# Attention masks as a product on VectorE instead of matmuls on TensorE

## The edit

The two identity matmuls of each unit go, and each score matmul now writes its own 128 columns outright. VectorE multiplies the probabilities in SBUF, in place, by a table of zeros and ones, one instruction per head, as the first thing of its step t; TensorE's values wait for this product instead of the exponential. All operands of the product are bfloat16.

```diff
@@ pe_scores
-        for w in bk.due("pe", *emptied, ("ident", l), ("masks", l), *[(n, l, p, tb) for n in ("q", "k") for tb in range(NTB)]):
+        for w in bk.due("pe", *emptied, *[(n, l, p, tb) for n in ("q", "k") for tb in range(NTB)]):
             pe.wait_ge(*w)
-        wd = unit_width(u)
         parts = unit_parts(u)
-        for hh in range(2):
-            pe.matmul(ps[b + hh][:, 0:wd], IDENT, MSK[:, pat // 2, 0:wd], start=True, stop=False)
         for j, (keys, queries) in enumerate(parts):
             for hh in range(2):
-                mm = pe.matmul(ps[b + hh][:, 128 * j:128 * j + 128], KT[rows(hh), p, keys], QT[rows(hh), p, queries], start=False,
-                               stop=j == len(parts) - 1)
+                mm = pe.matmul(ps[b + hh][:, 128 * j:128 * j + 128], KT[rows(hh), p, keys], QT[rows(hh), p, queries], start=True, stop=True)
@@ pe_values
-            for w in bk.due("pe", *emptied, ("v_in", l, p, 2), *[("pexp", l, v) for v in range(20 * p, 20 * p + 4)]):
+            for w in bk.due("pe", *emptied, ("v_in", l, p, 2), *[("masked", l, v) for v in range(20 * p, 20 * p + 4)]):
...
-        for w in bk.due("pe", ("v_in", l, p, pat), ("pexp", l, t)):
+        for w in bk.due("pe", ("v_in", l, p, pat), ("masked", l, t)):
@@ dve_mix
         for t in range(NU + 5):
+            if t < NU:
+                dve_mask(dve, l, t)
             if t - 2 in LAST:
...
+    def dve_mask(dve, l, t):
+        u = UNITS[t]
+        wd = unit_width(u)
+        dst, _ = p_tile(l, u)
+        for w in bk.due("dve", ("pexp", l, t), ("masks", l)):
+            dve.wait_ge(*w)
+        for hh in range(2):
+            ins = dve.tensor_tensor(out=dst[:, hh, 0:wd], in0=dst[:, hh, 0:wd], in1=MSK[:, u[1] // 2, 0:wd], op=ALU.mult)
+        ins.then_inc(*bk.hit("pmask", ("masked", l, t)))
@@ _host_tables
-    m_same = np.where(q >= k, 0.0, -2.0 ** 20).astype(np.float32)
-    m_next = np.where(q <= k, 0.0, -2.0 ** 20).astype(np.float32)
+    m_same = (q >= k).astype(np.float32)
+    m_next = (q <= k).astype(np.float32)
```

More of the change, by code:

```diff
@@ L36 @@
               "y", "ynorm", "ws0", "ws1", "ws2", "ws3", "wv", "gw", "csn0", "csn1", "ones_v", "rope", "q", "k", "vs", "vd0", "vd1",
-              "vr0", "vr1", "vr2", "vr3", "vr4", "pexp", "o_out", "rinv", "attn", "diag", "glu_s", "glu", "conv", "ln", "silu",
+              "vr0", "vr1", "vr2", "vr3", "vr4", "pexp", "pmask", "o_out", "rinv", "attn", "diag", "glu_s", "glu", "conv", "ln", "silu",
               "bx", "bg", "lam", "lamv", "u", "ub", "gate", "decay", "beta", "lru", "memx", "memn", "km", "vm", "qm", "pm",
```

## The computation

```python
DILATED_PATTERNS = ((128, 1), (512, 4), (2048, 16))     # (window, dilation)

s = jnp.einsum('bnqrhd,bnkrhd->bnrhqk', qb, kk).astype(jnp.float32) * (Dh ** -0.5)
...
rel = qi - ki + n
mask = (rel >= 0) & (rel <= n) & (blk_start + ki - n >= 0)
s = jnp.where(mask[None, :, None, None], s, -jnp.inf)
m = jnp.max(s, axis=-1, keepdims=True)
p = jnp.exp(s - m)
den = jnp.sum(p, axis=-1, keepdims=True)
o = jnp.einsum('bnrhqk,bnkrhd->bnqrhd', (p / den).astype(v.dtype), vv)
```

## Where the time went without the edit

| | us |
|---|---|
| time, median of 3 runs | 2542.31 |
| lowest and highest | 2535.49 to 2652.11 |
| the profiled execution, its time | 2529.97 |
| the profiled execution, span of the slowest core | 2528.1 |
| TensorE matmuls busy | 2282.3 (90%) |
| VectorE busy | 1239.3 (49%) |
| ScalarE busy | 1211.7 (48%) |
| GpSimd busy | 559.4 (22%) |
| mask matmuls (L604), 320 in both layers, summed durations | 93.2 in the page's largest group |

### One profiled run, no edit

How to read it: one execution, slowest core, us unless ns; L and a number is a source line. 1 busy time by engine, 2 the same in 40 slices (tenths; PEclk the granted TensorE clock), 3 DMA queues, 4 the chain that set the end, 5 groups by cost and what they waited for, 6 DMA issues and landing times.

```text
span 2528.1 us, 34844 instructions; the slowest of 8 cores (2518.4 to 2528.1 us)
## 1 busy us (share of the span) xinstructions
PE 2282.3 (90%) x12704; PEld 1073.6 (42%) x12704; DVE 1239.3 (49%) x1271; ACT 1211.7 (48%) x1581; POOL 559.4 (22%) x696
## 2 busy tenths in 40 slices
PE   2998988898899999999999899989789999998895
PEld 0443544445334444444444344544434344443342
DVE  2443154334354971698155324433543398429932
ACT  1121687864565551445213038877555556334331
POOL 1134000011002451345111710000101044214420
PEclk8999999999999999999999999999999999999998
DMA  8445311356224565356466351116624256435633
GB/s 190 82 87 104 71 39 33 120 97 100 36 41 68 74 92 74 66 102 120 75 108 124 68 121 39 38 37 164 90 40 67 42 71 91 74 54 99 117 59 95
DMA packets 132131, 206.85 MB, mean 82 GB/s; under 512 B 52608, under 2 KB 59008, under 8 KB 131968
## 3 DMA queue, kind: packets, MB, share of 16 engines
q0 software_dynamic: 76768, 130.91, 35.7%
q1 hardware_dynamic: 55200, 73.73, 9.1%
HBM read 312.41 MB, written 23.07 MB: 133 GB/s over the span
## 4 chain that ended last, share of the span: by engine, by line
PE 65%; ACT 9%; issue 9%; DVE 9%; DMA 5%; POOL 3%; DVEq 0%; ACTq 0%; POOLq 0%
PE psum L322 28%; PE psum L1164 12%; PE psum L311 11%; POOL DGS L518 3%; DMA WS<-w_in 3%; PE psum L669 2%; PE psum L607 2%; PE psum L636 2%; PE psum L207 1%; PE psum L410 1%; PE psum L604 1%; DVE UU L1216 1%; DVE GT L1216 1%; PE psum L219 1%; DVE XA L294 1%
## 5 line engine op out<-in xcount | busy, mean ns | idle before, releaser
L322 PE MATMUL psum<-HB,WS 128*128 128x512 bf16 x1664 | 369.0, 381 | 24.9 <-DVE UU L1213 18.6
L322 PE MATMUL psum<-HA,WS 128*128 128x512 bf16 x1664 | 365.0, 379 | 3.3 <-DVE GT L1220 1.9
L1164 PE MATMUL psum<-G,WD 128*128 128x512 bf16 x1408 | 308.5, 379 | 0.0
L361 ACT ACTIVATE SQY<-psum 128x1024 bf16<-128x1024 f32 x96 | 98.3, 1024 | 368.4 <-PE psum L1164 251.1
L1257 POOL TENSOR_TENSOR G<-GT,UU 128x1024 bf16<-128x1024 f32 x88 | 219.8, 2498 | 206.0 <-ACT GT L1189 89.9
L322 PEld LDWEIGHTS psum<-HB,WS 128*128 128x128 bf16 x1664 | 162.1, 98 | 228.0 <-issue 38.1
L322 PEld LDWEIGHTS psum<-HA,WS 128*128 128x128 bf16 x1664 | 161.8, 98 | 199.2 <-issue 5.2
L1164 PEld LDWEIGHTS psum<-G,WD 128*128 128x128 bf16 x1408 | 137.8, 98 | 166.1
L492 DVE TENSOR_TENSOR RT<-psum,CSN 128x512 f32<-128x512 f32 x128 | 88.3, 691 | 227.3 <-PE psum L311 227.0
L311 PE MATMUL psum<-HA,WS 128*128 128x512 bf16 x768 | 173.8, 385 | 22.4 <-DMA WS<-w_in 19.6
L311 PE MATMUL psum<-HB,WS 128*128 128x512 bf16 x768 | 173.8, 387 | 19.9 <-DMA WS<-w_in 19.9
(11 more groups left out here) (151 smaller groups left out, 3422.0 us busy)
## 6 DMA issues: line engine op xcount, KB each, us to landing
WS<-w_up POOLq DMA_DIRECT2D x176, 256.0 KB, 4.3
WS<-w_in POOLq DMA_DIRECT2D x96, 256.0 KB, 5.2
WD<-w_dn POOLq DMA_DIRECT2D x64, 352.0 KB, 4.5
VR<-vd SPq DMA_DIRECT2D x24, 768.0 KB, 4.9
XA<-xT SPq DMA_DIRECT2D x16, 512.0 KB, 10.0
XB<-xT SPq DMA_DIRECT2D x16, 512.0 KB, 13.5
WS<-w_out POOLq DMA_DIRECT2D x32, 256.0 KB, 4.1
WS<-w_mkv POOLq DMA_DIRECT2D x32, 256.0 KB, 5.1
```

The source lines that it names most:

```text
L322: mm = pe.matmul(ps[b + tq], WS[:, s, kc, :], rhs(kc, tq), start=kc == 0, stop=kc == 7)
L361: act.activation(out=SQY[:, slot, :], in_=pair(bk.bank(tile)), func=AF.Square).then_inc(*bk.hit("sq", ("sq", nm, oc)))
L1164: mm = pe.matmul(ps[b + tq], WD[:, n % 3, i, :], G[:, gc, tbs(tq)], start=gc == 0, stop=gc == NGC - 1)
```

## Timing with the edit

Slower: a run takes 1.1% more time than it did.

The kernel became slower: a median of 2568.51 us against 2540.52 us, a ratio of 1.0108 with a 95% interval of [1.0085, 1.0131]. In some executions the cores of one die run at a lower granted clock and take some per cent longer, whatever the kernel, and every ratio here leaves those out. The forecast was 2520 us in a range of 2478 to 2562: the time lies outside the range, and it moved the other way, by 1.1%.

The account below looks back on a forecast made before the run. TensorE was taken to set most of the mixing stage's pace, with ScalarE close behind. Per layer 34 - 16 - 7 = 11 us gained, 22 us in all, gave 2520 us, with a range of 2478 to 2562.

Parts of the forecast that it names:

- 80 units give 34 us per layer: On TensorE in the mixing stage: removing 160 mask matmuls, at 0.43 us a pair, saves 34 us per layer.
- The step on the copy: VectorE's copy of an output tile stands behind a waiting multiplication: about 1 us on each of 16, 16 us per layer.
- Another 7 us: Multiplications delayed where VectorE also runs scan and taps, and ScalarE's 184 us not shrinking: 7 us lost per layer.
- VectorE's speed: 160 added multiplications of 128x512 per layer: at most 110 us at 688 ns each, estimated about 70 us in bfloat16.
- Capacity suffices: VectorE has room for the multiplications in the 239 us stage, busy at most 208 us; order is what costs.
- The slower case named in the prediction: Multiplications keep 688 ns, drains hold TensorE some 3 us: 34 - 48 - 12, 26 us lost per layer, about 2594 us.

## Looking back

### Why the prediction was wrong

The prediction was a gain of 11 us per mixing stage: 34 us from the removed matmuls, less 16 us for copies of output tiles that stand behind multiplications, less 7 us for other delays. The stage became 15.8 us longer, 239.0 to 254.8 us, and the kernel 1.1% slower.

**The main cause: the multiplications cost 25.5 us per stage and the removed matmuls bring 9.6 us.** With the multiplications added and the matmuls kept, a stage took 264.5 us against 239.0; with the matmuls removed and no multiplications, 229.4; with both parts of the change, 254.8. The two parts add up: 239.0 + 25.5 - 9.6 = 254.9.

**The step that failed most: "80 units give 34 us per layer".** The pace of a pair of mask matmuls in the chain of waits, 0.43 us, was multiplied by the number of units as if all of it lay on the path that ends last. It was also a little too much work: only 136 of the 160 have 512 columns, and at this pace all 160 come to about 32 us. By the traces of one core, before and with matmuls and multiplications both left out, this is where it went:
- 15.6 us became idle time of TensorE (28.7 to 44.3 us). It waited longer for exponentials (15.4 to 24.2 us), for the copy of an output tile (8.3 to 11.7 us), and for two smaller inputs from ScalarE. TensorE arrived earlier at inputs that weren't there earlier.
- TensorE's busy time fell by 27.9 us only. The rest, some 4 to 6 us, is by this difference matmuls that ran slower: the granted clock of the stage went from 0.95 to 0.90 of 2.4 GHz, and the busy time of the values' 32-column matmuls rose from 20.0 to 23.0 us with the same work. By the trace's clock records TensorE was busy at the lower level, 1.2 GHz, for 18 us of the stage before and for 34 us without the mask matmuls. The Trainium skill ("TensorE: Matmul & The Clock Gate", Part 1) has this clock fall to its lower level when the engine idles; the traces agree in direction, 0.90 with 44.3 us of idle time against 0.95 with 28.7.
- 12.3 us, on that core, came off the time.

Was it ScalarE's queue that took the gain? With about 21 us of the recurrence's activations taken from ScalarE per stage, the removal brought 10.8 us, hardly more than the 9.6 us without. So the idle time isn't owed to those activations alone.

**The step on the copy was right in kind and not far off in size.** It put 16 us per layer on copies behind multiplications. Moving only the copy in front of the multiplication, all work kept, shortened the stage from 254.8 to 243.3 us, by 11.5 us. TensorE's waits for the copy show the path: 8.3 us before, 40.3 after, 20.1 with the copy moved. Multiplying 2 columns instead of up to 512 in the unchanged place kept 31.2 us of these waits and still took 11.5 us longer than no multiplication (229.4 to 240.9).

**"Another 7 us", for all other delays, was mis-sized.** The width of the multiplications costs 13.9 us per stage (240.9 to 254.8), and as much is left over the kernel with neither matmuls nor multiplications when the copy goes first (229.4 to 243.3). On one core that remainder (228.1 to 242.1 us) is 8.4 us more of waits for the copy, 6.6 us of values that wait for a multiplication, and 5.7 us more of busy TensorE at a clock of 0.87 instead of 0.90, less some 7 us of other waits that became shorter. So a multiplication adds its length between exponential and values and in front of the next copy; how much of that the granted clock adds is open.

VectorE's speed was not the error: the prediction allowed up to 688 ns for one multiplication, and it took 421 ns. The Trainium skill ("VectorE: DVE Perf Modes", the perf-mode tier table) gives bfloat16 tensor_tensor twice the float32 rate; at 128x512 the traces show 1.6 times, 421 against 688 ns. About 70 us per stage had been estimated by it, though half of the 110 us at the float32 time would be 55; VectorE's busy time rose by 51.6 us (99.07 to 150.70 on one core), as 24 of the 160 are narrower and two in a row take 0.76 us together.

**"Capacity suffices" was true and decided nothing.** After the change TensorE was busy for 190 of 256 us, ScalarE 186, VectorE 151. The stage is set by chains that pass from engine to engine in each step.

**The lower clock does not explain the cost of the multiplications; how much it takes from the removal is open.** With the multiplications added and the matmuls kept, the slowest kernel of the series had 0.94, nearly the 0.95 of the kernel before. With the matmuls removed the clock fell each time, in the changed kernel to 0.86, with TensorE busy at the lower level for 48 us of the stage against 18 us before. No run held the clock. One comparison gives a size: in the second stage of the kernel with matmuls and multiplications both left out, the eight cores run the same program, and took 227.1 us at a clock of 0.92, 228.5 and 228.7 us at 0.89, and 230.6 to 232.0 us at 0.87. That is about 0.9 us per 0.01 of the clock. With the clocks of both stages, as medians of the cores (0.96 before, 0.89 with the matmuls only removed, 0.87 after the change), I estimate from it that the lower clock takes 6 to 7 us of the removal and is some 8 us of the changed kernel's 15.8. This is an estimate and not shown: it may as well be longer waits that lowered the clock of a core.

The slower case named in the prediction, 48 us of copies that hold TensorE for some 3 us each and multiplications of 688 ns, had one of the right paths at too high a price: TensorE's waits for the copy rose by 32.0 us, and 11.5 us came back when the copy went first.

### What to carry to other kernels

When several engines are each busy for some three quarters of a stage or more (here TensorE 88%, ScalarE 77%), work taken from the busiest pays only until it meets the next engine's result: here 9.6 of some 34 us, while 21 us less on the second busiest engine made the stage 19.8 us shorter. An instruction placed on a half-idle engine is priced by what stands behind it in that engine's order: before adding a wait to a queue, see whether something later in the queue (here the copy that frees an accumulator) is already due. Put such copies ahead of new waits; that alone gave back 11.5 of 15.8 us per stage, though the change still did not pay.

### What the runs showed of the hardware

The granted clock fell after a stretch with gaps in TensorE's work and rose again with steady work. One place in the kernel before (stretch, length, busy us of TensorE, its weight loads, VectorE, ScalarE and GpSimd, then mean granted clock, DMA share, GB/s):

```profile
426.00:436.00 10.00, 5.27 (x42) 2.84 (x40) 9.07 (x11) 5.61 (x7) 0.00 (x0) 0.88 0.01 2
436.00:446.00 10.00, 8.13 (x69) 4.91 (x70) 4.29 (x5) 3.26 (x5) 0.00 (x0) 0.61 0.26 79
446.00:456.00 10.00, 10.00 (x65) 5.23 (x65) 2.52 (x3) 7.57 (x11) 0.00 (x0) 1.00 0.01 2
```

TensorE is busy for 5.27 us of the first stretch; in the second the mean clock is 0.61, so for most of it the lower level, 1.2 GHz, was granted; and with TensorE busy throughout the third it is back at 2.4 GHz. In every pair of kernels the one without the mask matmuls had the lower clock in the stage: 0.90 against 0.95, 0.86 against 0.94, 0.93 against 0.98. Taking work from TensorE thus cost some speed of the matmuls that stayed: the values' 32-column matmuls were busy for 23.0 instead of 20.0 us.

A bfloat16 multiplication of two SBUF operands on VectorE took 421 ns at 128x512, against 688 ns for the float32 one; at 128x2 it took 155 ns.
